# Second buffers for two state-space tables, and a quarter's outputs in two column tiles of one PSUM bank

### What is the reference?

```python
a_re, a_im = mag * jnp.cos(li * dt), mag * jnp.sin(li * dt)
bu_re = jnp.einsum('blgh,gph->lbgp', ug, bb_re)
bu_im = jnp.einsum('blgh,gph->lbgp', ug, bb_im)
_, _, h_re, h_im = lax.associative_scan(_complex_linear_combine, (a_re_t, a_im_t, bu_re, bu_im), axis=0)
y = (jnp.einsum('ghp,lbgp->blgh', c_re, h_re) - jnp.einsum('ghp,lbgp->blgh', c_im, h_im))
y = y.reshape(bsz, seq, SSM_WIDTH) + d_skip * uf
```

### Which lines change?

BA and W2 get a second buffer each: for odd quarters BA lies in the last 1024 columns of ADA (GATE2) and W2 in columns 3072 to 4095 of ADA. GpSimd waits, before it builds the tables of quarter q, for bT and y of quarter q - 2, and no longer for bT and y of quarter q - 1. The outputs of a quarter's eight groups, 64 rows by 128 columns each, go into one bank instead of two: even groups into PSUM partitions 0 to 63, odd groups into 64 to 127, with the products of a pair of groups issued alternately. ScalarE's eight copies all follow the end of that one group.

```diff
     def s5_apply(q):
-        return [("v1", q), ("v2", q), ("gs", q)] + (s5_build(q + 1) if q + 1 < NQ else []) + [("y", q, n) for n in range(2)]
+        return [("v1", q), ("v2", q), ("gs", q)] + (s5_build(q + 1) if q + 1 < NQ else []) + [("y", q)]
...
         CAb = [take(1152), XT[:, 512:1664]]
+        BAb, W2b = [BA, GATE2], [W2, ADA[:, 3 * DM:4 * DM]]
...
             def s5_tables(q):
-                CA = CAb[q % 2]
-
-                if q:
-                    taken(pool, ("bT", q - 1, 1))
+                CA, BA, W2 = CAb[q % 2], BAb[q % 2], W2b[q % 2]
+
                 if q > 1:
-                    taken(pool, ("y", q - 2, 1))
+                    taken(pool, ("bT", q - 2, 1))
+                    taken(pool, ("y", q - 2))
...
-                if q:
-                    taken(pool, ("y", q - 1, 1))
                 tt(v4(W2), coef(Z, 8, q), powers(Are, 1, 8, q))
...
-            taken(pool, ("y", NQ - 1, 1))
+            taken(pool, ("y", NQ - 1))
...
-                for n in range(2):
-                    g0 = QG * q + 4 * n
-                    for g in range(4):
-                        b = done(act, ("y", q, n))
-                        ins = A(Yv[:, g0 + g], b[0:NC, P * g:P * (g + 1)].rearrange("c (t h) -> c t h", h=GH), ACT.Copy)
-                    takes(ins, ("y", q, n))
+                b = done(act, ("y", q))
+                for g in range(QG):
+                    o = NC * (g % 2)
+                    ins = A(Yv[:, QG * q + g], b[o:o + NC, P * (g // 2):P * (g // 2 + 1)].rearrange("c (t h) -> c t h", h=GH), ACT.Copy)
+                takes(ins, ("y", q))
...
-                        ins = tr(b[:, P * g:P * (g + 1)], BA[:, P * (4 * n + g):P * (4 * n + g + 1)])
+                        ins = tr(b[:, P * g:P * (g + 1)], BAb[q % 2][:, P * (4 * n + g):P * (4 * n + g + 1)])
...
-                CA = CAb[q % 2]
-                for n in range(2):
-                    b = begin(("y", q, n))
-                    for g in range(4):
-                        gg = 4 * n + g
-                        c, o = slice(NC * gg, NC * (gg + 1)), b[0:NC, P * g:P * (g + 1)]
+                CA, W2 = CAb[q % 2], W2b[q % 2]
+                b = begin(("y", q))
+                for j in range(QG // 2):
+                    both = [(gg, slice(NC * gg, NC * (gg + 1)), b[NC * (gg % 2):NC * (gg % 2 + 1), P * j:P * (j + 1)])
+                            for gg in (2 * j, 2 * j + 1)]
+                    for gg, c, o in both:
                         mm(o, GC[:, c], CA[:, 144 * gg + GH:144 * (gg + 1)], start=True, stop=False)
+                    for gg, c, o in both:
                         mm(o, GS[:, c], W2[:, P * gg:P * (gg + 1)], start=False, stop=False)
+                    for gg, c, o in both:
                         ins = mm(o, uc[:, c], W3[:, P * gg:P * (gg + 1)], start=False, stop=True)
-                    end(ins)
+                end(ins)
```

More of the change, by code:

```diff
@@ L1673, in _ @@
             ada_piece(7)
-            taken(pe, ("y", NQ - 1, 1))
+            taken(pe, ("y", NQ - 1))
             yv = UB[0:NC, :].rearrange("c (t n) -> c t n", t=CH)
```

### What did one profiled run look like?

How to read it: one execution, slowest core, us unless ns; L and a number is a source line. 1 busy time by engine, 2 the same in 40 slices (tenths; PEclk the granted TensorE clock), 3 DMA queues, 4 the chain that set the end, 5 groups by cost and what they waited for, 6 DMA issues and landing times. The chain is left out here.

```text
span 1296.5 us, 15046 instructions
## 1 busy us (share of the span) xinstructions
PE 1156.8 (89%) x5628; PEld 533.1 (41%) x5629; DVE 485.0 (37%) x1134; ACT 221.6 (17%) x440; POOL 232.8 (18%) x244
## 2 busy tenths in 40 slices
PE   3899886987899999998788999999999999998754
PEld 1345554443545444443433344444444344343222
DVE  0034788548632311344552222322322223221138
ACT  6112222131324100012001111111111111111101
POOL 6744664000000000002001111111111111111100
PEclk9899887988899999998898999999999999999977
DMA  9753100530403212220698999999999999999486
GB/s 347 205 180 124 25 10 7 198 130 0 194 2 135 92 65 81 82 73 18 259 381 330 421 415 419 418 410 419 420 419 414 397 422 396 412 392 392 153 341 251
DMA packets 84617, 319.25 MB, mean 246 GB/s; under 512 B 29168, under 2 KB 32240, under 8 KB 55872
## 3 DMA queue, kind: packets, MB, share of 16 engines
q1 hardware_dynamic: 64656, 278.72, 54.2%
q0 software_dynamic: 13488, 36.23, 7.2%
q10 hardware_dynamic: 6400, 3.33, 1.1%
HBM read 301.33 MB, written 28.31 MB: 254 GB/s over the span
## 5 line engine op out<-in xcount | busy, mean ns | idle before, releaser
L1513 PE MATMUL ps<-uTs,ring 128*128 128x512 f32 (+2 forms) x496 | 232.1, 626 | 3.3 <-DMA ring<-in_w_in 2.6
L1846 PE MATMUL ps<-ring,XT 128*32 128x512 f32 (+1 forms) x1152 | 215.3, 598 | 11.9 <-DMA ring<-in_w_exp_up 5.8
L1513 PEld LDWEIGHTS ps<-uTs,ring 128*128 128x128 f32 (+2 forms) x496 | 96.6, 199 | 124.2 <-issue 119.6
L1375 DVE TENSOR_TENSOR uTs<-uTs,ps 128x256 f32<-128x256 f32 x44 | 18.6, 422 | 282.1 <-ACT uTs L1023 282.1
L759 POOL DMA_INDIRECT XT<-u_rows,idx x45 | 46.0, 1022 | 402.4 <-DVE idx L1364 379.8
L1876 PE MATMUL ps<-ring,uTs 128*32 128x512 f32 (+1 forms) x576 | 112.3, 619 | 0.5 <-DMA ADA<-in_w_exp_down 0.4
L1846 PEld LDWEIGHTS ps<-ring,XT 128*32 128x32 f32 (+1 forms) x1152 | 62.8, 119 | 114.0 <-issue 110.1
L1846 PE MATMUL ps<-ADA,XT 128*32 128x512 f32 (+1 forms) x320 | 86.5, 600 | 0.0
L1813 PE MATMUL ps<-ring,XT 128*128 128x512 f32 x192 | 84.4, 592 | 0.0
L1416 DVE TENSOR_SCALAR uTs<-ps,gat 128x512 f32<-128x512 f32 x44 | 33.0, 751 | 114.7 <-PE ps L1876 80.1
L1493 PE MATMUL ps<-ident,XT 128*128 128x128 f32 x400 | 57.6, 289 | 16.7 <-DMA XT<-u_rows,idx 10.5
(11 more groups left out here) (323 smaller groups left out, 1453.8 us busy)
## 6 DMA issues: line engine op xcount, KB each, us to landing
ring<-in_w_exp_gate SPq DMA_DIRECT2D x52, 1024.0 KB, 14.8
ring<-in_w_exp_up SPq DMA_DIRECT2D x52, 1024.0 KB, 25.2
ring<-in_w_exp_down SPq DMA_DIRECT2D x52, 1024.0 KB, 24.5
ring<-in_w_ada SPq DMA_DIRECT2D x12, 2048.0 KB, 13.2
ring<-in_w_in SPq DMA_DIRECT2D x7, 2048.0 KB, 8.9
ADA<-in_w_exp_gate SPq DMA_DIRECT2D x12, 1024.0 KB
ADA<-in_w_exp_up SPq DMA_DIRECT2D x12, 1024.0 KB
ADA<-in_w_exp_down SPq DMA_DIRECT2D x12, 1024.0 KB, 24.8
```

Of the source, the lines that this page charges most:

```text
L1513: ins = mm(b[0:rows_, 0:cols], l, r, start=(k == 0), stop=(k == len(chunks) - 1))
L1846: ins = mm(a3(ps[0][c, :], 2), xgT[par][:, k, c], wgu[r][:, k], start=(k == 0), stop=(k == KD - 1))
```

### What were the times without the change?

| | |
|---|---|
| median of three runs | 1297.75 us (1296.67 to 1298.02) |
| the profiled execution's own time | 1298.73 us |
| its span in the profile | 1296.5 us |
| mean granted TensorE clock | 0.947 |
| busy: TensorE, VectorE, GpSimd, ScalarE | 1156.8, 485.0, 232.8, 221.6 us |
| window 120 to 160 us: TensorE, VectorE, GpSimd busy; clock | 35.94, 31.76, 19.02 us; 0.91 |
| window 160 to 200 us | 30.01, 35.08, 27.54 us; 0.84 |
| window 200 to 240 us | 33.85, 34.30, 9.96 us; 0.82 |
| window 240 to 280 us | 34.51, 11.38, 1.77 us; 0.95 |

### What was predicted before the run?

VectorE was taken to set the pace in the state-space quarters, about 125 to 240 us. Terms 1.5 + 2.4 + 1.8 + 3 + 1 = 9.7 us gave 1288 us, range 1282.5 to 1295.5.

### Faster or slower?

New time over old: 0.9966, so close to no change.

The changed kernel takes 1293.65 us (median of six, 1291.69 to 1294.96) against 1298.24 us for the kernel before (1296.67 to 1299.85): ratio 0.9966, 95% interval 0.9953 to 0.998, so 4.4 us faster with an interval of 2.6 to 6.1. In a second comparison it took 1293.53 us against 1297.19 us, ratio 0.9975 (0.9964 to 0.9986). The forecast was 1288 us, 9.7 us less: the direction is right, the size is about twice what was measured.

What follows compares the result with a forecast made beforehand.

Steps and rivals of the forecast that it cites:

- GpSimd's head start: State-space part: GpSimd builds W2 of quarter one in its 22 us rest, making every later quarter's tables about 7 us sooner.
- The last scan: End of the state-space part: its operations, said to run slower beside GpSimd, give some 1 us.
- The tables of quarters two and three: GpSimd's tables for later quarters are ready about 7 us sooner, and both of TensorE's table waits vanish.
- An output block in two column tiles: TensorE's output products in each quarter take half of 5.5 us at best.
- For the first quarter: After the first quarter the output block shrinks, but eight copies follow its end instead of four: 1.5 us.
- VectorE's waits of 2.44 and 1.81 us: TensorE gets ahead of VectorE in quarters two and three, so waits of 2.4 and 1.8 us disappear.
- The last index scores: GpSimd finishes before them; 1.42 us each beside it, 0.77 after it stopped: five return about 3 us.
- The q weights: Their load starts when the last gate projection ends; TensorE waits 2.63 us, so the shorter last output block gives nothing.
- The last step: The 9.7 us should survive into the long TensorE-bound and DMA-bound stages behind the state-space part.
- The rival that would have made the kernel slower: Longer TensorE rests drop its clock to 1.2 GHz; thirty projection records cost 13 us, for 1301 us; slower 0.04.

### Why was the prediction right in direction and twice too large?

**The main cause of the measured outcome.** The change won time between 125 and 240 us, as forecast, and lost a part of it ahead of them, where the prediction had put nothing. In two profiled executions of the changed kernel the stretch from the first chunk inputs of the state-space part (v1 of quarter zero) to the q projections took 115.4 and 111.7 us where it had taken 124.2, so 8.7 and 12.5 us less. The stretch ahead of it, from the first transposes of the C tables to those chunk inputs, took 51.49 and 53.20 us where it had taken 49.12, so 2.4 and 4.1 us more. The gain is there because VectorE sets the pace between 125 and 240 us, and the change takes away its waits for TensorE and part of its contention with GpSimd. The second buffers alone gave 0.9965 of the time before (1292.71 us), the column tiles alone 0.9975 (1295.12 us), both together 0.9966 and, compared again, 0.9975: the two parts do not add up. A likely reason, not shown by itself, is that they fill the same waits.

**The step that failed.** The step was GpSimd's head start. The prediction reckoned with it as W2 of quarter one put into a rest of 22 us, at no cost to anyone, and did not ask what else the dropped waits let loose. With a second BA the wait for bT of quarter zero (TensorE's transposes of the first BA) is gone too, and GpSimd starts the tables of quarter one at 87 us instead of 102.5 us, beside VectorE's operations for the phases of quarter zero. Those went from 0.43 to as much as 2.35 us and from 0.69 to as much as 2.72 us each, and ended at 107.3 instead of 94.6 us. ScalarE waited 8.76 us for them, TensorE 2.33 us for ScalarE, and v1 of quarter zero came 2.4 us late (4.1 us in the second execution), at the head of the chain that all four quarters follow. The 1.7 us between the two are clock: behind the same wait of 2.33 us sixteen gate projection records took 8.83 us in the second execution, with a granted clock of 0.50 from 112 to 114 us, and 7.13 us in the first. That is a missing term of -2.4 to -4.1 us in a sum of +9.7 us.

**The experiment that shows it.** With nothing changed but two lines that hold GpSimd until bT of quarter zero is taken out, the stretch from the C tables to v1 of quarter zero returned to 49.12 us in both executions, the same as before the change. The kernel took 1288.41 us beside 1293.53 us of the changed kernel (1287.79 us in an earlier comparison, 10.8 us under the kernel before). So the hold returns some 5 us, as much as the forecast was too high. The profiles place 3.2 and 3.8 us of it up to the q projections; the rest lies behind them and is not explained.

**The sum without that term came out near, in part by luck.** From the C tables to the q projections the two executions with GpSimd held took 9.6 and 12.2 us less than the kernel before, where 9.7 us had been forecast. But two things in that stretch were not as forecast. The last scan was said to have run slower beside GpSimd and to give 1 us. It had not: its three main operations took 1.22, 0.68 and 0.68 us before and after, and no product ahead of the q projections waits for them. And a gain from TensorE's clock was not in the sum. From the chunk inputs of the last quarter to the end of its gate projections TensorE took 13.8 us before, at a granted clock of 0.71, after a wait of 3.77 us. In the two executions with the hold it took 11.6 and 10.1 us (0.85 and 1.00), in those of the changed kernel 13.3 and 10.1 us (0.74 and 1.00). The first and the last record group of that stretch in the kernel before, then in the second execution of the changed kernel (TensorE's timelines):

```profile
220.36 3.65 PE L1584 MATMUL ps<-ring 128*128 128x64 f32 x16 [3.77 <-ACT ring L857]
...
225.84 8.31 PE L1513 MATMUL ps<-uTs,ring 128*128 128x512 f32 x16
```

```profile
214.51 1.97 PE L1581 MATMUL ps<-ring 128*128 128x64 f32 x16 [0.48 <-ACT ring L855]
...
217.49 7.13 PE L1510 MATMUL ps<-uTs,ring 128*128 128x512 f32 x16
```

**Why VectorE slowed down.** The Trainium skill, page "SBUF — State Buffer", section "Who interferes with whom", says that VectorE and GpSimd share one pair of ports: when VectorE is in a 2-port mode, whoever issues first has the pair for the whole instruction and the other "fully blocks", and a VectorE instruction with two SBUF inputs contends with a GpSimd instruction that reads SBUF. The traces agree: a 0.43 us operation took 2.12 us where GpSimd's took 2.07 to 2.08 us, and a 0.69 us one with two inputs in SBUF took up to 2.72 us.

**The terms that held.**
- The tables of quarters two and three are early, by the 7 us that were forecast: the last CA operation of quarter two ended at 157.4 instead of 164.2 us, and TensorE's waits of 4.0 and 6.1 us ahead of the kernel products are gone.
- An output block in two column tiles took 2.8 us instead of 5.5, about the half that was assumed.
- For the first quarter 1.5 us were forecast from the shorter block less four more copies behind it. The tiles alone gave 1.3 us there; the changed kernel -0.4 us in one execution, where the block ran mostly at half clock and took 4.5 us, and 1.4 us in the other.
- VectorE's waits of 2.44 and 1.81 us ahead of the first scores vanished (with GpSimd held, 1.28 and 1.00 us were left in one of two executions).
- The last index scores fell from 1.42 to 0.78 us each, 3.2 us for five; about 3 us had been forecast.
- The q weights are still loaded only when the last gate projection ends. TensorE waits 5.38 us for them instead of 2.63 us, and nothing is gained from the shorter last block.

**What the sum did not see besides.** Contention moved as well as went away. In one execution the scores of 384 columns took 2.07 us each where they had taken 1.29 us, 3.9 us more for five. In the other they took 1.30 us, and the phases ahead of them were slowed instead. Between the first scores of quarters one and three the changed kernel still gained 5.3 and 4.6 us.

**The last step, that the lead survives to the end, held only in part.** In its first profiled execution the changed kernel is 7.2 us ahead at the q projections (0.85 us of it from before the C tables), 7.8 us ahead near 1070 us, 5.6 us ahead at the first final sum and 4.5 us at the end. Of the lead that is lost, 2.0 us are longer waits for an expert's weights, 8.1 and 1.6 us where there were 5.2 and 2.5 us, while the transfers run at 386 to 418 GB/s from 700 to 1200 us in both kernels. Whether this is a bound of the transfer stage or the scatter of executions stays open. From the q projections to the end the kernel before took 1054.3 us in its one profile and the seven others 1055.1 to 1058.7 us, with no clear relation to their lead; every one of them gave back 0.8 to 4.3 us against that single profile. No run was made to part the two.

The rival that would have made the kernel slower, a TensorE clock of 1.2 GHz over the projections behind, did not come there: the 64 records of the q projections took 29.32 us after and 29.27 us before, although the rest ahead of them had doubled, from 2.63 to 5.38 us. The clock did fall behind the new wait at 110 us, in one of two executions, and that cost 1.7 us.

### What carries over to other kernels?

When a wait is dropped, list every instruction that it held back, not only the one meant to move: here the useful part was the later quarters, and the early start in the first one cost 5.1 us, more than the 4.4 us that the whole change gained. A second buffer for an engine off the critical path should be paired with the question of what runs beside it now; if VectorE sets the pace and GpSimd shares its time, hold GpSimd out of VectorE's critical operations by a wait that need not be there for the data. Before a term is forecast from contention, look whether the very instruction was slow: the last scan was not. And two changes that both fill one engine's waits are to be priced together, not added.

### What did the runs show of the hardware?

- The same VectorE operation on 128x512 fp32 took 0.43 us with GpSimd at rest and 2.12 us beside GpSimd's 128x1024 products; a scalar_tensor_tensor of 512 columns 0.78 us against 1.42 us. GpSimd lost far less: its 512-column products took 1.10 us alone and 1.17 to 1.43 us beside VectorE.
- VectorE's operations with an operand in PSUM kept their time beside GpSimd: v1 times the cosines took 0.69 us at 157.84 us in the changed kernel with GpSimd at work, and 0.69 us at 120.13 us in the kernel before with GpSimd at rest.
- Which operations are hit changes from execution to execution of one kernel. Between the first scores of quarters one and three the two executions of the changed kernel took 65.8 and 66.5 us, those with GpSimd held 68.2 and 66.5 us.
- The same rest of TensorE, 2.33 us near 108 us, was followed by half clock (granted 0.50 from 112 to 114 us) in one execution of the changed kernel and by full clock (1.00) in the other.
- The 48 records of an output block took 2.8 us in two column tiles of 64 with pairs issued alternately, and 5.5 us in a single one, both at full clock (two records of the kernel before start where four of the changed kernel do, every 0.22 us).
